# Decoder block on eight cores: the first pass ends tile by tile, loads and value stores in another order, and sums over partitions as two bf16 halves

### Which function is being tuned?

```python
# x (4, 4096, 2048) float32; 8 attention heads and 8 gMLP heads of 128; D_FF 8192
h = rmsnorm(x, norm_mix_g[l])
z = jnp.einsum('bsd,de->bse', h, w_in[l])      # q, k, v, 8 forget gates, zu, zv
log_f = jax.nn.log_sigmoid(z[..., o3:o4] + b_f[l])
attn = forgetting_attention(q, k, v, log_f)    # causal softmax(q.k/sqrt(D) + F[t] - F[s]) v
gm = chunked_spatial_gating(zu, zv, gmlp_ln_g[l], gmlp_ln_b[l], w_s[l], b_s[l])
merged = jnp.concatenate([rmsnorm(attn, attn_out_g[l]), rmsnorm(gm, gmlp_out_g[l])], axis=-1)
x = x + jnp.einsum('bse,ed->bsd', merged, w_out[l])
h2 = rmsnorm(x, norm_ffn_g[l])
a = jax.nn.relu(jnp.einsum('bsd,df->bsf', h2, w_ff1[l]))
x = x + jnp.einsum('bsf,fd->bsd', a * a, w_ff2[l])
return rmsnorm(x, norm_final_g)
```

### What was edited?

The last second-layer group of the first pass goes through all 16 output rows of its first tile and then of its second; its last weight piece is loaded into the fourth slot of the ring. Squares, norm and part of the final norm of the first tile follow during the second tile. Sums over partitions are split: GpSimd copies the fp32 sum to bf16 and subtracts, and TensorE multiplies ones with both bf16 halves into one bank; this holds for six tiles of the first norm, the four attention norms and four norms around the MLP. The values of the last of the eight tiles are stored in three parts, each behind its matmuls. Query loads are issued ahead of key and value loads, constants after the third tile, the first MLP weight pieces of a pass two additions earlier, and the first attention step of the first pass two groups later. In the output projection the order of the banks changes, and the wait for the previous tile's adds moves from its first to its fourth group.

```diff
         return 15 - i if t % 2 else i
 
     def halves_in_turn(p, fg):
-        return p == NP - 1 and fg == NFG - 1
+        return fg == NFG - 1
 
     def p_out(t, i):
         if t % 2 == 0:
@@ -190,7 +190,9 @@
         done = GROUPS * p + 32 + 48 * fg
         if r < 4:
             return done + 4 * (r + 1)
-        return done + 16 + (48 if halves_in_turn(p, fg) else 8 * (r - 3))
+        if fg == NFG - 1:
+            return done + 16 + (48 if p == NP - 1 else 16 + 4 * (r - 3))
+        return done + 16 + 8 * (r - 3)
 
     slot_of, before_in_slot, loads_through = [], [], []
     holds = [-1, -1, -1, -1]
@@ -201,6 +203,11 @@
         return groups_through(holds[k]) if holds[k] >= 0 else k - 3
 
     for piece in range(N_PIECES):
+        if piece == PIECES - 1:
+            slot_of.append(3)
+            before_in_slot.append(-1)
+            loads_through.append(1)
+            continue
         slot = min(range(4 if piece >= PIECES + OUTS else 3), key=slot_free)
         slot_of.append(slot)
...
     xq = [at(o, "xq%d" % i, [128, 4, 512], F32) for i, o in enumerate((oI, oI + 8 * KB, oI + 16 * KB, oC))]
     sqx = [at(oF + (4 + 4 * i) * KB, "sqx%d" % i, [128, 2, 512], F32) for i in range(2)]
     sxacc = at(oF + 12 * KB, "sxacc", [128, 512], F32)
+    xhl = at(oI + 26 * KB, "xhl", [128, 2, 512], BF16)
     Rx = [at(oF + 14 * KB, "Rx0", [128, 512], F32), at(oI + 24 * KB, "Rx1", [128, 512], F32)]
 
...
     sq = A.alloc("sq", [128, 512], F32)
...
     R = [A.alloc("R%d" % i, [128, 512], F32) for i in range(2)]
...
     sqT = [A.alloc("sqT%d" % i, [128, 512], F32) for i in range(2)]
...
     sq1s, sqs = (sq, sqT[0]), (sqacc, sacc[0])
+
+    sqhl = [at(o, "sqhl%d" % i, [128, 2, 512], BF16) for i, o in enumerate((sq_off, sqT_off))]
+    Rhl = [at(R_off + 2 * i * KB, "Rhl%d" % i, [128, 2, 512], BF16) for i in range(2)]
+    SPLIT_NORMS = (0, 2, 3, 4)
 
...
-    M_LEAD, M_TAIL = 4, 216
+    M_LEAD, M_TAIL = 6, 216
...
     def op_banks(tt):
-        return (1, 3, 4) if tt == 0 else (0, 1, 5, 7)
+        return (1, 3, 4) if tt == 0 else (0, 5, 7, 1)
...
-    FINAL_ROOT = {2: 2, 3: 3, 6: 0, 7: 1, 8: 5}
+    FINAL_ROOT = {2: 1, 3: 2, 6: 0, 7: 1, 8: 5}
...
     def sq_no(ev, k):
-        return 32 + 2 * k + ev - 2 if ev in (2, 3) else 16 * ev + k
+        return 16 * ev + k
 
     def add_no(ev, k):
-        return 30 + 2 * (k - 1) + ev - 2 if ev in (2, 3) else 15 * ev + k - 1
+        return 15 * ev + k - 1
...
             for i in range(4):
                 load_xq(1, i)
-            for dst, src in ((par[:, 0:1], par_d[:]), (g2col[:], g2col_d[:]), (gacol[:], gacol_d[:]),
-                             (ggcol[:], ggcol_d[:]), (lngcol[:], lngcol_d[:]), (lnbcol[:], lnbcol_d[:]), (gfcol[:], gfcol_d[:]), (wsTf[:], wsT_d[:])):
-                e.dma_start(out=dst, in_=src).then_inc(s_const, 16)
 
             for oi in range(2, NT):
                 if oi == 2:
                     e.wait_ge(s_w["k1"], 16)
                 for i in range(4):
                     load_xq(oi, i)
+                if oi == 2:
+                    for dst, src in ((par[:, 0:1], par_d[:]), (g2col[:], g2col_d[:]), (gacol[:], gacol_d[:]),
+                                     (ggcol[:], ggcol_d[:]), (lngcol[:], lngcol_d[:]), (lnbcol[:], lnbcol_d[:]), (gfcol[:], gfcol_d[:]), (wsTf[:], wsT_d[:])):
+                        e.dma_start(out=dst, in_=src).then_inc(s_const, 16)
 
             def load_kv(q, h, j):
                 done = (s_kv0 if q < 2 else s_kvm)[kv_slot(q, h, j)[0]]
@@ -617,20 +636,24 @@
                 for i in range(first[2 * st], first[2 * st + 2]):
                     q, h, n = items[i][0], items[i][1], items[i][2]
                     u = unit_of(i)
+                    if n == n_of[q] - 1 and u + 2 < 16 * (st + 1):
+                        q2, h2 = (u + 2) // NH, (u + 2) % NH
+                        e.wait_ge(s_PV, i + 1)
+                        if u >= NH:
+                            load_F(q2, h2)
+                        if q2 == 1 and h2 == 4:
+                            e.wait_ge(s_kst[1], 16 * (NT + 1))
+                        if q2 >= 1 and u + 2 >= NH + 2:
+                            load_q(q2, h2)
+                    if n == n_of[q] - 1 and u in (NH - 3, NH - 2):
+                        e.wait_ge(s_PV, i + 1)
+                        e.wait_ge(s_kst[0], 16 * (NT + 1))
+                        load_q(1, u - NH + 3)
...
-                    if n == n_of[q] - 1 and u + 2 < 16 * (st + 1):
-                        q2, h2 = (u + 2) // NH, (u + 2) % NH
-                        e.wait_ge(s_PV, i + 1)
-                        if u >= NH:
-                            load_F(q2, h2)
-                        if q2 == 1 and h2 in (0, 4):
-                            e.wait_ge(s_kst[h2 // 4], 16 * (NT + 1))
-                        if q2 >= 1:
-                            load_q(q2, h2)
...
             e.wait_ge(s_kst[1], 16 * NT)
-            e.wait_ge(s_vst, 16 * NT)
+            e.wait_ge(s_vst, 16 * (NT + 2))
             load_kv(0, 2, 0)
             att = attention_steps(0)
             for n in range(32):
@@ -734,40 +757,41 @@
             e.wait_ge(s_kst[0], 16 * (NT + 3))
             e.wait_ge(s_kst[1], 16 * (NT + 3))
             e.wait_ge(s_mst, 16 * NCH)
+            load_q(2, 0)
+            load_F(2, 0)
             load_kv(2, 0, 0)
-            load_F(2, 0)
-            load_q(2, 0)
+            e.wait_ge(s_g, g_f1(0, 0, 1) + 1)
             load_kv(2, 0, 1)
+            load_q(2, 1)
+            load_F(2, 1)
             load_kv(2, 0, 2)
-            load_F(2, 1)
-            load_q(2, 1)
             att = attention_steps(1)
             for un in range(32 * NFG):
                 for _ in m_steps[un]:
                     next(att)
                 if un == M_TAIL + 6:
                     e.wait_ge(s_mta, 4 * NH)
-                    load_mTg(3)
                 if 32 * NFG - 28 <= un < 32 * NFG - 24:
                     load_x(2, un - 32 * NFG + 28)
             e.wait_ge(s_g, g_f1(0, NFG - 1, 15) + 1)
             load_mTa(2)
             load_mTg(2)
             o2 = p_out(2, 0)
-            for piece in range(o2, o2 + 4):
-                load_out(piece)
+            load_out(o2)
             store_out(0, 0)
+            load_out(o2 + 1)
             store_out(0, 1)
-            load_out(o2 + 4)
             store_out(0, 2)
+            load_out(o2 + 2)
             store_out(0, 3)
-            load_out(o2 + 5)
-            for i in (3, 2, 1, 0):
+            load_out(o2 + 3)
+            for n, i in enumerate((3, 2, 1, 0)):
                 e.wait_ge(s_out[0][i], 16)
                 load_x(3, i)
-                if i == 2:
-                    load_out(o2 + 6)
-            for piece in range(o2 + 7, o2 + OUTS):
+                load_out(o2 + 4 + n)
+                if n == 1:
+                    load_mTg(3)
...
@@ -797,7 +821,7 @@
                 if oi <= 1:
                     e.wait_ge(s_xa0, 8 * (oi + 1))
                 else:
-                    e.wait_ge(s_xa, 8 * (oi - 1))
+                    e.wait_ge(s_xhl, oi - 1)
                 e.wait_ge(s_xl, oi)
                 if oi in (1, 2):
                     e.wait_ge(s_evA, use_cnt[use_no["v", oi - 1, 2, 3]])
@@ -805,9 +829,17 @@
                 if oi < NCH:
                     e.wait_ge(s_xcl, oi)
                     for b in range(4):
-                        ins = e.matmul(ps[PS_F][:, b:b + 1], lhsT=sxacc[:, b * 128:(b + 1) * 128], rhs=ones_f[:, 0:1], start=True, stop=True)
+                        if oi <= 1:
+                            ins = e.matmul(ps[PS_F][:, b:b + 1], lhsT=sxacc[:, b * 128:(b + 1) * 128], rhs=ones_f[:, 0:1], start=True, stop=True)
+                            continue
+                        e.matmul(ps[PS_F][:, b:b + 1], lhsT=xhl[:, 0, b * 128:(b + 1) * 128], rhs=ones_b[:, 0:1], start=True, stop=False)
+                        ins = e.matmul(ps[PS_F][:, b:b + 1], lhsT=xhl[:, 1, b * 128:(b + 1) * 128], rhs=ones_b[:, 0:1], start=False, stop=True)
                     ins.then_inc(s_xcsum, 1)
-                e.matmul(ps[PS_ST][:], lhsT=ones_f[:], rhs=sxacc[:], start=True, stop=True).then_inc(s_xsum, 1)
+                if oi <= 1:
+                    e.matmul(ps[PS_ST][:], lhsT=ones_f[:], rhs=sxacc[:], start=True, stop=True).then_inc(s_xsum, 1)
+                else:
+                    e.matmul(ps[PS_ST][:], lhsT=ones_b[:], rhs=xhl[:, 0, :], start=True, stop=False)
+                    e.matmul(ps[PS_ST][:], lhsT=ones_b[:], rhs=xhl[:, 1, :], start=False, stop=True).then_inc(s_xsum, 1)
 
             def values(oi, pi, b):
                 n = use_no["v", oi, pi, b]
...
                     yield
 
             def attention_squares(q):
-                e.wait_ge(s_sqa, NH * (q + 1))
+                e.wait_ge(s_ahl, q + 1)
                 if q == 0:
                     e.wait_ge(s_an, TAIL_U)
                 else:
                     e.wait_ge(s_lnl, NH * (q + 1))
```

(152 more changed lines are left out.)

### What did one profiled run look like?

The page is one execution under the profiler, slowest core; times in us unless marked ns, Lnnn a source line. Parts: engine busy times, 40 slices in busy tenths (PEclk is TensorE's granted clock), DMA queues, the critical chain, the costliest instruction groups (busy, mean ns, idle before and its releaser), DMA issues.

```text
span 3177.1 us, 46939 instructions; the slowest of 8 cores (3153.2 to 3177.1 us)
## 1 busy us (share of the span) xinstructions
PE 3104.8 (98%) x15265; PEld 1484.4 (47%) x15265; DVE 1404.3 (44%) x2308; ACT 893.9 (28%) x1431; POOL 1018.4 (32%) x1046
## 2 busy tenths in 40 slices
PE   7999999999999999999999999999999999999998
PEld 4555555444444344444444444443444444444445
DVE  4313234763455365656656565435232232233225
ACT  3231303662322234343444434131101000100103
POOL 1342401680003356656555665142200000000005
PEclk9999999999999999999999999999999999999999
DMA  9677445662134555555555544645654344434443
GB/s 206 163 162 166 107 96 105 137 130 59 41 127 173 126 106 101 99 104 103 109 101 101 104 93 88 140 101 197 138 115 77 72 77 80 78 72 77 80 78 122
DMA packets 97354, 350.25 MB, mean 110 GB/s; under 512 B 9952, under 2 KB 36704, under 8 KB 67168
## 3 DMA queue, kind: packets, MB, share of 16 engines
q0 software_dynamic: 25728, 163.62, 29.9%
q1 hardware_dynamic: 51456, 163.71, 18.5%
q10 hardware_dynamic: 19936, 19.92, 1.8%
HBM read 466.73 MB, written 52.49 MB: 163 GB/s over the span
## 4 chain that ended last, share of the span: by engine, by line
PE 92%; DMA 4%; DVE 2%; issue 1%; ACT 1%; SPq 0%; POOL 0%; DVEq 0%; POOLq 0%; ACTq 0%
PE ps L1146 27%; PE ps L1165 27%; PE ps L863 13%; PE ps L816 5%; PE ps L872 3%; PE ps L942 3%; PE ps L930 3%; PE ps L1051 3%; PE ps L1053 3%; PE ps L836 1%; DMA Vs<-vst 1%; DMA Q<-QTs 1%; DMA wring<-w_ff 1%; DMA xq<-x_ext 1%; DVE X L1802 1%
## 5 line engine op out<-in xcount | busy, mean ns | idle before, releaser
L1146 PE MATMUL ps<-h2T,wring 128*128 128x512 bf16 x4096 | 929.4, 380 | 4.8 <-DMA wring<-w_ff 4.8
L1165 PE MATMUL ps<-aT,wringb 128*128 128x512 bf16 (+1 forms) x4224 | 923.9, 373 | 0.3 <-DVE X L1824 0.3
L1165 PEld LDWEIGHTS ps<-aT,wringb 128*128 128x128 bf16 x4224 | 411.9, 98 | 465.2 <-issue 3.5
L1146 PEld LDWEIGHTS ps<-h2T,wring 128*128 128x128 bf16 x4096 | 401.3, 98 | 484.0 <-issue 14.2
L1960 POOL TENSOR_TENSOR accm<-accm,Pm 128x512 f32<-128x512 f32 (+3 forms) x416 | 436.6, 1050 | 208.5 <-ACT Pm L1328 185.1
L1824 DVE TENSOR_TENSOR X<-X,ps 128x512 f32<-128x512 f32 (+1 forms) x528 | 347.2, 668 | 316.9 <-PE ps L1165 316.7
L863 PE MATMUL ps<-hT,W 128*128 128x512 bf16 x2048 | 482.7, 381 | 0.1
L1328 ACT ACTIVATE Pm<-Tm,NEGF 128x512 bf16<-128x512 f32 x448 | 302.7, 676 | 501.8 <-DVE Tm L1582 271.9
L1582 DVE SCALAR_TENSOR_TENSOR Tm<-ps,Fm 128x512 f32<-128x512 f32 x448 | 283.3, 633 | 299.4 <-PE ps L930 262.9
L1448 ACT ACTIVATE aT<-ps 128x512 bf16<-128x512 f32 x256 | 152.2, 594 | 856.9 <-DVE ps L1818 856.3
L1818 DVE SCALAR_TENSOR_TENSOR ps<-ps,R 128x512 f32<-128x512 f32 x256 | 178.8, 698 | 449.0 <-PE ps L1146 447.6
(11 more groups left out here) (173 smaller groups left out, 2186.5 us busy)
## 6 DMA issues: line engine op xcount, KB each, us to landing
wring<-w_ff POOLq DMA_DIRECT2D x64, 1024.0 KB, 9.1
wringb<-w_ff POOLq DMA_DIRECT2D x64, 1024.0 KB, 9.0
wring<-w_out_b SPq DMA_DIRECT2D x26, 1024.0 KB, 5.1
xq<-x_ext SPq DMA_DIRECT2D x16, 1024.0 KB, 15.2
xq<-x_own SPq DMA_DIRECT2D x16, 1024.0 KB, 8.9
X<-x_own SPq DMA_DIRECT2D x16, 1024.0 KB, 13.2
KVm<-KTs SPq DMA_DIRECT2D x56, 256.0 KB, 4.5
KVm<-Vs SPq DMA_DIRECT2D x56, 256.0 KB, 5.8
```

The costliest lines, as they stand in the source:

```text
L1146: ins = e.matmul(ps[PS_FF[m_f1(p, fg, n) % 3]][:], lhsT=wring[slot_of[piece]][:, c, j * 128:(j + 1) * 128], rhs=h2T[hf][:, c, :], start=(i ...
L1165: ins = e.matmul(ps[PS_FF[m % 3]][:, a:z], lhsT=wring2[slot_of[piece]][:, c, j * 128:(j + 1) * 128], rhs=aT[:, hf, c, a:z], start=(c == 0) ...
```

### How long did it take before?

| | |
|---|---|
| times of three runs | 3163.65, 3170.20, 3520.14 us |
| median | 3170.2 us |
| time of the profiled execution | 3179.16 us |
| its span, slowest core (core 2) | 3177.1 us, granted TensorE clock 0.990 |
| spans of the eight cores | 3153.2 to 3177.1 us, clocks 0.990 to 0.998 |
| TensorE matmul busy | 3104.8 us (98%), 15265 instructions |
| VectorE, ScalarE, GpSimd busy | 1404.3, 893.9, 1018.4 us |
| granted clock by stretch (us from the start) | 485 to 535: 0.93; 535 to 710: 0.98; 1000 to 1065: 0.95; 1065 to 1100: 0.85; 2142 to 2180: 0.93; 2180 to 2215: 0.93; 2256 to 2292: 0.91 |
| last value store (DMA, in the chain of waits) | 485.32 to 517.34 us |
| waits of TensorE for loads of queries | 3.7 us in 3 |
| GpSimd's add of two 128x512 fp32 tiles in the norms | 1.17 us |
| DMA | 350.25 MB, mean 110 GB/s |

### What happened to the run time?

The edit saved 0.67% of the run time.

| | before | after |
|---|---|---|
| median of all six runs | 3168.62 us | 3145.24 us |
| runs compared: number, median | 4, 3166.39 us | 6, 3145.24 us |
| their range | 3163.65 to 3170.20 us | 3144.82 to 3149.12 us |
| profiled execution | 3179.16 us | 3149.12 us |
| spans of the eight cores in it | 3153.2 to 3177.1, mean 3162.5 us | 3132.3 to 3147.6, mean 3140.4 us |

The ratio of the times is 0.9933, with a 95% interval of 0.9920 to 0.9947: some 21 us faster (3166.4 to 3145.2).

What follows compares the result with a forecast made beforehand. TensorE was taken to bound the kernel, busy 3104.8 of 3177.1 us. Waits of 27.6 us, slow clock of some 24 us and sums of 6 us made 58 us; 38 credited gave 3132 us, 8 times in 10 between 3110 and 3156.

Steps and rivals of the forecast that it cites:

- two thirds of the sum: Over the whole kernel: of 58 us to be won on this core, 38 us were credited, giving 3132 us.
- the add's wait: Between the first two output projections: 3.5 of 4.4 us of TensorE waiting for the add would go.
- the stretch that follows it at half speed: After a wait TensorE runs at the lower clock: eight matmuls took 3.57 us instead of 1.73; gone with the wait.
- 27.6 us of waits: TensorE waits for the last value store, queries, the add, the first pass's start and between the passes would go.
- 24 us of slow clock: Seven low-clock stretches, 3.5, 3.5, 3.3, 5.3, 2.7, 2.5 and 3.2 us, would go when the waits go.
- 6 us of sums: Fourteen sums over partitions: two bf16 matmuls replace two fp32 ones of 0.86 us, saving 0.43 us each.
- 4.5 us wait for a load at the start of the first pass: At the start of the first pass: one of two TensorE waits, 4.5 and 1.2 us, counted as winnable.
- the value store's wait: At the last value store: a 4.4 us wait, of which stores in parts leave only a part at the end.
- the query loads' waits: At the queries: 3.7 us of TensorE waiting, counted among the waits aimed at.
- the norm of tile 0: Only here, three groups after its last add, might GpSimd's copies and subtractions, about 1.2 us each, be on the path.
- 10.3 us of waits and 8.4 us of slow clock: Between the passes: waits of 5.8, 0.9 and 3.6 us, and low-clock losses of 2.7, 2.5 and 3.2 us, would go.
- output weights that come late: Risk at the first pass's end: output weights come free later and queue behind stores waiting for the final norm; unsized.

### Why was the prediction right in direction and range, and which steps missed?

The forecast was 3132 us, between 3110 and 3156, against 3145.2 us measured: faster, within 2%, and by 21 us where 38 were forecast. It started from 3170.2 us, and the median of the runs compared is 3166.4 us. The time is inside the range because the range was wide, and because two thirds of the sum were taken: of 58 us to be won, 21 came.

**The main cause of the gain is that TensorE waits less and runs less at the lower clock level, in several places of which none gives most of it.** In the mean of the eight cores its waits after the first 100 us fell from 34.8 to 25.3 us, 9.5 us, and the time at half clock from 20.5 to 11.1 us, which is worth 4.7 us. These are 14 of the 22 us by which the mean span of the profiled executions fell. The rest is a start 1.1 us earlier and some 7 us of TensorE's own work, of which the fourteen sums over partitions in bf16 halves are 6 us (0.43 us each).

The two largest places are the output projections. The one behind the first pass became 9.8 us shorter (69.3 to 59.5 us), since the pass now ends with one tile after the other; with the old turns of the tiles put back alone it took 68.4 us. But that order costs 4.4 us in the last group of the pass, so it is worth 4.5 us net. The first two output projections became 6.3 us shorter (122.1 to 115.8 us); with the wait for the last add back ahead of the second one alone, they took 120.5 us. With all sums back in fp32, TensorE's waits and low stretches shrank by about as much as its work grew, so the halves are worth 0 to 2 us.

The time of the slowest core tells another order. With the old end of the first pass put back the kernel took 3147.8 us, with the old wait 3148.9 us, with all sums in fp32 3147.5 us and with the last values stored whole 3150.7 us. None of these is clear of the changed kernel: three intervals overlap its own, and the second has two times and no interval. With the old orders of loads and stores it took 3156.1 us, 11 us more and clear of it. Only 3.6 us of the 11 are in the mean of the cores, though; the others are a wider spread: the time lies 12.4 us above the mean of the cores, against 7.0 us. Before the change that distance was 9 to 10 us, so most of the 11 us is no share of the 21 that could be added to the others. In the median over the runs the mean of the cores fell by 20 us (3158.2 to 3138.1 us). Put back one at a time, the parts account for some 13 of them: 4.5 us for the end of the first pass, 4.7 for the add's wait, 3.6 for the orders of loads and stores. For the rest no run shows which part it belongs to.

**Right: a short wait can also cost a slow clock.** The prediction added to each wait the stretch that follows it at half speed. After the change the stretches from 482 to 530 and from 990 to 1090 us have the clock 1.00 on the slowest core, where it was 0.93, 0.95 and 0.85 on the slowest core before. The forecast had 6.8 us for the add's wait (3.5 us of waiting and 3.3 us of slow clock); that stage became 6.3 us shorter, and 4.7 us longer again when this wait alone was put back. In the traces a matmul of 512 columns starts 0.216 us after the one before it at the full clock, which is 2.4 GHz, and 0.427 us after it at the lower level, which is 1.2 GHz (core 2 before the change behind 1004.9 us, core 4 after it behind 2084.3 us). The Trainium skill, "TensorE: Matmul & The Clock Gate", section "Wait — 56ns, not 53.3ns?", gives 215.7 ns at the full clock and 426.7 ns at the low one; the trace agrees with both.

**Missed: the base of the sum.** The forecast counted 27.6 us of waits, 24 us of slow clock and 6 us of sums, 58 us in all, on the slowest core of one profile. That core had a span of 3177.1 us, where the mean of the eight was 3162.5 us. In the mean of the cores the same kinds of waits (for values, queries, weights and adds) were 21.2 us, and the slow clock cost 10.3 us (20.5 us at half speed), less than half of the 24. The 4.5 us wait for a load at the start of the first pass stood on no other core. The forecast did name this and took two thirds, which was still too much.

**Missed: that the waits only go.** Of the 21.2 us of waits aimed at, 14.4 went. But 5.6 us came in new places: 2.2 us at the third x tile, 1.1 us more at the first attention norm, and 2.3 us for a weight piece at the end of the first pass. The forecast had no term for any of these. Each is taken up below.

**Missed: the query stage.** The forecast had the value store's wait, the query loads' waits and their slow clocks, some 15 us on that core. The first of them went on every core, and the mean of the stage fell by only 2.6 us (241.0 to 238.4). In its place came waits for later keys and values, 4.4 us in three on core 4 and 2.8 us in the mean. The DMA share in this part of the stage was 0.66 to 0.75 on the eight cores (530 to 704 us), where it had been 0.66 to 0.67 (535 to 710 us), at much the same 128 to 137 GB/s. That the transfers of this stage would bound it whichever comes first is argued from that, not shown.

**Missed: the sums in halves.** The saving on TensorE was sized well: a sum that took 0.86 us as two fp32 matmuls takes 0.43 us as two in bf16. But the forecast took GpSimd's copies and subtractions to be off the path, except perhaps at the norm of tile 0, and this failed in two other places. GpSimd in the changed kernel (out<-in, count, then busy time, mean ns, idle before):

```profile
L1966 POOL TENSOR_TENSOR xhl<-sxacc,xhl 128x512 bf16<-128x512 f32 x6 | 6.9, 1153 | 0.9
...
L1964 POOL CAST xhl<-sxacc 128x512 bf16<-128x512 f32 x6 | 3.7, 610 | 0.8
```

A split takes 0.61 and 1.15 us, with the wait between them 1.9 us. At the third x tile the last add had ended just ahead of TensorE's turn, and TensorE waited 2.1 to 2.2 us on all eight cores, with a slow clock on four of them. At the first attention norm GpSimd, idle on average, was in the middle of a row of adds one behind another. The timeline of core 4 there (start, us, engine, line, and in brackets the idle time before with what ended it):

```profile
581.54 1.27 POOL L2054 TENSOR_TENSOR sqacc<-sqacc,sq 128x512 f32<-128x512 f32 x1
582.95 0.61 POOL L2058 CAST sqhl<-sqacc 128x512 bf16<-128x512 f32 x1
583.70 1.16 POOL L2060 TENSOR_TENSOR sqhl<-sqacc,sqhl 128x512 bf16<-128x512 f32 x1
...
587.12 7.67 POOL L2027 TENSOR_TENSOR acc<-acc,Pb 128x512 f32<-128x512 f32 x6
...
593.58 0.51 ACT L1378 ACTIVATE Pb<-Tq,NEGF 128x256 bf16<-128x256 f32 x1 [0.68 <-POOL acc L2027]
...
596.74 0.75 DVE L1690 SCALAR_TENSOR_TENSOR mTa<-anq,gacol,Lc 128x512 bf16<-128x512 f32 x1 [2.90 <-ACT Lc L1396]
...
599.28 0.38 PE L962 MATMUL ps<-Q,KV 128*128 128x512 bf16 x1 [2.79 <-DVE Tq L1631]
```

The split sits between the squares and the adds, each later add frees its buffer later, ScalarE's exponentials wait for the buffers and the norm's root waits behind them, VectorE waits for the root, and TensorE stands 2.8 us, with the slow clock on all eight cores. With these two sums alone in fp32 the first wait was gone, the second 1.2 us as before the change, and the kernel took 3142.8 us, 2.4 us less than the changed one; the intervals of the two overlap. Nothing was lost at tile 0's norm, the place that the forecast had named.

**Missed: the end of the first pass.** Between the passes the forecast had 10.3 us of waits and 8.4 us of slow clock, some 12 us after its two thirds, and the two output projections there did become 12.1 us shorter (69.3 to 59.5 and 58.0 to 55.7). Its risk, output weights that come late, was real but small, 2.5 us. The cost came earlier. With one tile after the other, four weight pieces are used in 16 groups of 1.73 us instead of 32, and the third piece may be loaded only once the first layer has left its slot. The chain of waits of core 4 (start, length, what):

```profile
2049.95 16.63 PE ps L1185 x77
...
2067.11 16.94 DMA wringb<-w_ff
...
2084.29 22.00 PE ps L1204 x88
```

The piece is issued at 2067.1 us when the first layer ends, it is needed 8 groups or 13.8 us later, and it takes 16.9 us: a wait of 3.9 us and the clock 0.94 behind it. GpSimd issues the fourth piece 0.6 us behind it, so two loads of 1 MB run side by side. On four cores the third piece took 16.5 to 16.9 us and TensorE waited 3.5 to 3.9 us. On the others it took 13.0 to 14.8 us, and the waits there were 0.3 to 1.8 us. The fourth piece took 18.9 to 21.4 us. With the old turns, where the fourth is issued 16 us later, the third piece took 13.2 to 15.4 us without TensorE waiting for it. The median of these loads over the run is 9.0 us on core 4, and with that there would have been no wait. On the four slow cores the third piece took 16.7 us in the mean, and 14.9 us with the old turns. The load beside it thus explains at most some 2 us of the 8 us above the median; where the rest comes from stays open. With the old turns the first pass is 4.4 us shorter and the third output projection 8.9 us longer.

### What carries over to other kernels?

Where the time is that of the slowest of eight cores, count a change in the mean of the cores and in their spread: with the old orders of loads put back the mean was 3.6 us longer and the time 11 us, and in the profiled execution a single core met every late load. Do not add up such differences in time, as each contains its own spread. Count the waits and the stretches at the lower clock on all cores too, since the slowest core of one profile showed 24 us of slow clock where the mean was 10. An engine that is two thirds idle can still be full at the moment at which work is added; look at the timeline in front of the operation that waits for it, and leave the sum in fp32 where GpSimd stands in a row of adds. Where a loop over two tiles is split into one after the other, each weight piece is needed twice as soon: compare the time from the freeing of its slot to its use with the longest landing time and not the median.

### What was unexpected in the hardware?

The same wait did not always bring the slow clock. With 2.2 us of waits behind VectorE at 600 us, 1.2 us the longest, the clock fell on three of eight cores in the run with all sums in fp32 and on seven in that with two. The add's wait of 3.3 us brought it on five of eight, and 3.4 us of the same wait on all eight before the change. After the change a wait of 2.1 to 2.2 us at the third x tile brought it on four of eight, and one of 2.8 us at 600 us on all eight. What decides it was not tested; what a wait costs with its slow clock can here only be given as a mean over cores.

A 1 MB load of second-layer weights landed after 16.5 to 16.9 us on four cores in the same place, against a median of 9.0 us in the run. The Trainium skill, "DMA: Bandwidth & Descriptors", section "Bandwidth", gives 6.15 us of engine time for 1 MB in a measurement with the other core of the pair idle. The loads here share the engines with others and convert from fp32 (1 MB is what they write), and no run shows one alone.
